# Projection weights in stretches of 512 columns: two units share four slots of the weight ring

### Which function is being tuned?

```python
def rmsnorm(x, g):
    return x * lax.rsqrt(jnp.mean(x * x, axis=-1, keepdims=True) + RMS_EPS) * g

# 1. token mixers; w_in is 1024 x 8192
proj = rmsnorm(h, norm_mix) @ w_in
q, k, v, cx, cb, cc, ga, gcv = jnp.split(proj, IN_SPLITS, axis=-1)
y_attn = stick_breaking_attention(heads(q), heads(k), heads(v))        # 16 heads
y_conv = cb * causal_short_conv(cc * cx, conv_w)
h = h + (sigmoid(ga) * (y_attn @ w_branch_attn) + sigmoid(gcv) * (y_conv @ w_branch_conv)) @ w_out

# 2. cross-attention; xattn_wq, xattn_wk are 1024 x 1024
xn, memn = rmsnorm(h, norm_xattn), rmsnorm(mem, norm_mem)
q, k, v = xn @ xattn_wq, memn @ xattn_wk, memn @ xattn_wv              # 4 heads of 256
h = h + softmax(q k^T / 16) v @ xattn_wo

# 3. experts; peer_w_query is 1024 x 2048
xn = rmsnorm(h, norm_ffn)
q = xn @ peer_w_query                                                  # 8 heads, 2 halves of 128
# top 16 of 128 keys for each half, top 16 of their 256 sums: expert_idx, gates
u = expert_u[expert_idx]                                               # 128 rows of 1024 per token
act = gelu(einsum('ced,cd->ce', u, xn))
h = h + einsum('ce,ced->cd', gates * act, expert_v[expert_idx])
return rmsnorm(h, norm_final)
```

### What was edited?

Two neighbouring units of the five kinds (n even and n + 1) now load together four slots of 256 rows by 512 columns, with `token_loads`; a run of memory is 2 KB. The even unit waits for all four slots, since each holds two of the eight row blocks; the odd unit finds them loaded. A slot is given back in the last job of the odd unit (`b` = 1), after the second of its two row blocks, the last slot by that job's end.

```diff
         CHUNK[unit] = len(LOADS)
         if kind in PAIRED and not (kind == "pq" and n == PH):
-            feature_loads(PAIRED[kind][0], PAIRED[kind][1] + 2 * n,
-                          ("first", 2 * FIRST[unit] + 2) if unit in FIRST else JOB[unit] + 1)
+            if n % 2 == 0:
+                token_loads(PAIRED[kind][0], PAIRED[kind][1] + 2 * n, JOB[(kind, h, n + 1)] + 1)
+            else:
+                CHUNK[unit] = CHUNK[(kind, h, n - 1)]
...
+            def half_of_wide(job, chunk, n, b, act):
+                wait_free(pe, job)
+                for k in range(KT):
+                    if k % 2 == 0 and b == 0 and n % 2 == 0:
+                        wait_load(pe, chunk + k // 2)
+                    w = wring[:, (chunk + k // 2) % RS, :].rearrange("p (k n) -> p k n", k=2)
+                    o = P * (2 * (n % 2) + b)
+                    mm = pe.matmul(bank(job)[:, 0:HN], w[:, k % 2, o:o + P], act[:, k, :],
+                                   start=(k == 0), stop=(k == KT - 1))
+                    if n % 2 and b and k % 2 and k < KT - 1:
+                        mm.then_inc(w_used, 1)
+                mm.then_inc(done(job), 1)
...
                 for b in range(2):
                     for k in range(KT):
-                        if k % 4 == 0 and b == 0 and i == 0:
-                            wait_load(pe, chunk + k // 4)
-                        w = wring[:, (chunk + k // 4) % RS, :].rearrange("p (k n) -> p k n", k=4)
-                        mm = pe.matmul(ps[:, b, P * i:P * (i + 1)], w[:, k % 4, P * b:P * (b + 1)],
+                        if k % 2 == 0 and b == 0 and i == 0:
+                            wait_load(pe, chunk + k // 2)
+                        w = wring[:, (chunk + k // 2) % RS, :].rearrange("p (k n) -> p k n", k=2)
+                        mm = pe.matmul(ps[:, b, P * i:P * (i + 1)], w[:, k % 2, P * b:P * (b + 1)],
                                        xT[:, k, P * i:P * (i + 1)], start=(k == 0), stop=(k == KT - 1))
-                        if i == HT - 1 and b == 1 and k == 3:
-                            mm.then_inc(w_used, 1)
...
                     for b in range(2):
-                        feature_job(job + b, chunk, b, memT if kind == "xk" else xT)
+                        half_of_wide(job + b, chunk, n, b, memT if kind == "xk" else xT)
...
                         for b in range(2):
-                            feature_job(job + b, chunk, b, xT)
+                            half_of_wide(job + b, chunk, n, b, xT)
```

### What did one profiled run look like?

How to read it: one execution, slowest core, us unless ns; L and a number is a source line. 1 busy time by engine, 2 the same in 40 slices (tenths; PEclk the granted TensorE clock), 3 DMA queues, 4 the chain that set the end, 5 groups by cost and what they waited for, 6 DMA issues and landing times.

```text
span 2013.6 us, 24000 instructions
## 1 busy us (share of the span) xinstructions
PE 1917.7 (95%) x9067; PEld 1230.9 (61%) x9067; DVE 1164.9 (58%) x2908; ACT 446.5 (22%) x1045; POOL 867.9 (43%) x786
## 2 busy tenths in 40 slices
PE   8999999999979999999998899999999889999998
PEld 7688886856866888885766565444445543333332
DVE  1022111012968888788889999877778764434321
ACT  2233211121202454221211454000013320111112
POOL 0000000000746333545647455744557776656653
PEclk9999999999989999999999899999999999999999
DMA  7533454434999977999899687999999999999997
GB/s 247 151 115 109 146 157 148 149 108 126 352 342 384 319 255 249 362 381 393 327 359 383 241 278 256 403 409 409 409 392 370 374 365 410 409 409 409 409 385 287
DMA packets 252439, 613.48 MB, mean 305 GB/s; under 512 B 18676, under 2 KB 121124, under 8 KB 252324
## 3 DMA queue, kind: packets, MB, share of 16 engines
q0 software_dynamic: 110592, 402.70, 52.9%
q1 hardware_dynamic: 141120, 208.17, 30.0%
q10 hardware_dynamic: 612, 1.07, 0.2%
HBM read 609.77 MB, written 2.10 MB: 304 GB/s over the span
## 4 chain that ended last, share of the span: by engine, by line
PE 67%; DMA 14%; DVE 9%; POOL 6%; issue 3%; ACT 2%; SPq 0%; POOLq 0%; DVEq 0%; ACTq 0%
PE ps L620 28%; PE ps L900 11%; PE ps L849 7%; DMA u_rows<-in_peer_u_dram,idx 7%; PE ps L635 7%; DVE u_rows L1400 4%; POOL u_rows L579 3%; PE ps L890 3%; PE ps L662 3%; POOL v_rows L593 3%; DMA v_rows<-in_peer_v_dram,idx_turned 2%; DMA wring<-in_peer_w_query_dram 1%; DMA wring<-in_w_in_dram 1%; PE ps L649 1%; PE ps L688 1%
## 5 line engine op out<-in xcount | busy, mean ns | idle before, releaser
L579 POOL DMA_INDIRECT u_rows<-in_peer_u_dram,idx x512 | 584.4, 1141 | 968.8 <-DVE idx L1386 504.7
L1400 DVE CUSTOM_DVE_ANT_0 u_rows<-u_rows,xn 128x1024 f32<-128x1024 f32 x512 | 620.7, 1216 | 187.2 <-DMA u_rows<-in_peer_u_dram,idx 184.4
L620 PE MATMUL ps<-xT,wring 128*128 128x256 f32 x2432 | 551.4, 385 | 25.7 <-DMA wring<-in_peer_w_query_dram 11.1
L620 PEld LDWEIGHTS ps<-xT,wring 128*128 128x128 f32 x2432 | 461.9, 192 | 93.9 <-DMA wring<-in_peer_w_query_dram 12.7
L900 PE MATMUL ps<-d_rows,gates 128*128 128x512 f32 x1024 | 455.2, 598 | 0.0
L900 PEld LDWEIGHTS ps<-d_rows,gates 128*128 128x128 f32 x1024 | 189.7, 190 | 265.0 <-issue 264.2
L849 PE MATMUL ps<-v_rows,diag 64*64 64x512 f32 x1928 | 235.6, 603 | 20.9 <-DMA v_rows<-in_peer_v_dram,idx_turned 18.7
L593 POOL DMA_INDIRECT v_rows<-in_peer_v_dram,idx x121 | 132.1, 1092 | 112.6 <-PE ps L849 89.1
L1095 ACT ACTIVATE diag<-ident,wgt 128x64 f32<-128x64 f32 x256 | 76.0, 336 | 419.0 <-PE ps L849 407.9
L849 PEld LDWEIGHTS ps<-v_rows,diag 64*64 64x64 f32 x1928 | 66.5, 133 | 151.8 <-issue 133.5
L890 PEld LDWEIGHTS ps<-hot_b,hot_a 128*128 128x128 f32 x1024 | 125.5, 198 | 50.7 <-issue 40.9
(11 more groups left out here) (204 smaller groups left out, 1755.8 us busy)
## 6 DMA issues: line engine op xcount, KB each, us to landing
wring<-in_w_in_dram SPq DMA_DIRECT2D x128, 512.0 KB, 4.7
d_rows<-in_peer_v_dram SPq DMA_DIRECT2D x128, 512.0 KB
wring<-in_peer_w_query_dram SPq DMA_DIRECT2D x32, 512.0 KB, 8.9
wring<-in_w_branch_conv_dram SPq DMA_DIRECT2D x16, 512.0 KB, 4.5
wring<-in_w_branch_attn_dram SPq DMA_DIRECT2D x16, 512.0 KB, 5.5
wring<-in_w_out_dram SPq DMA_DIRECT2D x16, 512.0 KB, 6.1
wring<-in_xattn_wq_dram SPq DMA_DIRECT2D x16, 512.0 KB, 6.4
wring<-in_xattn_wo_dram SPq DMA_DIRECT2D x16, 512.0 KB, 5.3
```

The costliest lines, as they stand in the source:

```text
L579: pool.indirect_dma_start(out=u_rows[:, n % URING, :], out_offset=None, in_=peer_u[0], in_offset=bass.IndirectOffsetOnAxis(ap=experts_of(g ...
L620: mm = pe.matmul(bank(job)[:, 0:HN], w[:, k % 4, P * b:P * (b + 1)], act[:, k, :], start=(k == 0), stop=(k == KT - 1))
L1400: dve.tensor_tensor_reduce(out=u, in0=u, in1=(xn2 if h else xn1)[:, i, :], scale=1.0, scalar=0.0, op0=ALU.mult, op1=ALU.add, accum_out=dot ...
```

### What were the times without the change?

| | before |
|---|---|
| time, median of 3 runs | 2017.12 us |
| profiled execution: its time, its span | 2015.38 us, 2013.6 us |
| TensorE busy (share of the span) | 1917.7 us (95%) |
| VectorE busy | 1164.9 us (58%) |
| HBM read, mean rate | 609.77 MB, 304 GB/s |
| all loads into `wring`, issue to landing, least / median / most | 3.2 / 4.7 / 29.4 us |
| 345 to 385 us (`xk` units, half 0): DMA share, rate | 0.51, 158 GB/s |
| 560 to 595 us (`q` and `k` units, half 1): TensorE busy, VectorE busy, DMA share | 24.0 us, 19.6 us, 1.03 |
| 958 to 986 us (`xq` units, half 1): what the chain of waits runs through | TensorE |
| 1030 to 1066 us (`pq` units, half 1): VectorE busy, DMA share | 35.4 of 36 us, 0.98 |
| 1066 to 1106 us (`pq` units, half 1): VectorE busy, DMA share | 39.4 of 40 us, 1.01 |

### What happened to the run time?

Change in run time: +2.4%.

The changed kernel takes 2066.66 us (median of 8 runs, 2057.76 to 2070.08) against 2017.24 us for the kernel before beside it: a ratio of 1.024, 95% interval 1.0219 to 1.026. The profiled execution took 2071.28 us.

A forecast was written before the change was run, and what follows sets the result against it. TensorE bounds these units in half 0; in half 1 it waits about 22 us for weights sharing full DMA engines with gathers. Terms -11, +6, +3, +2, -2 gave about -2 us: 2015 us, range 2002 to 2030.

The forecast's parts named there:

- the look-ahead in half 0: Half 0, pair boundaries: slots asked for 4.3 us ahead just suffice; 0 to 0.3 us lost at each of about 12.
- the loss at a boundary: Half 1, pair boundaries: at 3.8 us a slot plus some delay, 2 to 4.5 us lost at each of about 8.
- a gain: Half 1, q/k stage: faster weight loads could save up to 11 us of waiting, of which 6 is given back.
- The cross queries: Half 1, cross query: shorter look-ahead costs 2 to 4 us on the chain, entered as +3 in the sum.
- waits near the end of the expert queries: Half 1, end of expert queries: shortening this wait for weights is worth little, as VectorE is full there.
- The sharing of the queues: Half 1, weights beside gathers: queues alternate by packet; 2 KB packets at 85 ns raise weights from 81 to 137 GB/s.
- The way to the slower side: Half 1: every boundary costs the full 4.5 us while gathers also yield, some 2027 us; slower by over 0.2% had chance 0.35.

### Why was the prediction wrong?

**The measured cause.** The change leaves too little time between the return of a slot and the first use of its next load. Four of the six slots come back in the last 3.45 us of a pair's second unit, and the next pair's first unit wants all four of its own in its first 3.45 us; for two of them that is 4.3 us from return to use. In the cross-attention stage of half 0, where the DMA engines are more than half idle, the fourth slot landed 6.9 us after its return, and TensorE stopped. Waits for weights grew from 24.4 to 59.7 us. TensorE's busy time grew by 18.2 us for the same matmuls, with the mean granted clock down from 0.989 to 0.980 of full speed. With the same DMAs and ring, and the matmuls reordered so that slots come back earlier and are wanted later (about 8 us from return to use), the kernel took 2022.38 us instead of 2066.66; with an earlier return alone (6 to 7 us) it took 2038.07 us. With the slots of before and a return as late as in the change, but the late slots used a unit later (about 9.5 us), it took 2036.83.

**The step that failed: the look-ahead in half 0 was said to suffice, at 0 to 0.3 us at each of about 12 boundaries, 2 us in all.** It lost 31.6 of the 55.9 us between the two profiled executions: 4.3 in `q` and `k`, 11.9 in `xk` and `xq`, and 15.4 in the expert queries, whose four pairs are needed to make up the twelve (1.4 us of the 4.3 were lost before any reused slot was wanted). The prediction set 4.3 us against the least landing time in the trace, 3.2 us. But a late load has another issued just ahead of it: one of half 0 landed after 3.8 us and the next after 6.9; landings of 6.9 and 7.1 us stood on the chain. In the expert queries of half 0, by then beside the gathers, the fourth slots landed 10.1 and 10.2 us after issue, and waits for weights went from 1.1 to 11.2 us. The median of 4.7 us in the same row of the profile was already longer than the 4.3 us. The clock was missing too: in the `xk` and `xq` stage 6.6 us of waiting cost 11.9 us, as the granted clock averaged 0.95 there.

**In half 1 the loss at a boundary was sized at 2 to 4.5 us, and a gain was set against it.** Single waits were of that size (up to 4.0 us). For `q` and `k` 11 us of waiting was to be saved and 6 given back; what was given back ate up the whole, with waits of 11.0 us before and 11.3 after, and the stretch took 1.8 us more. The cross queries lost 10.9 us where 2 to 4 were forecast. A saving showed only once the look-ahead had been put back by the reordered matmuls: `q` and `k` of half 1, with the expert queries before them, then took 3.0 us less than before the change.

**That waits near the end of the expert queries are worth little, since VectorE is full there, held, but the new waits did not all come there.** In the changed kernel the chain leaves TensorE at 1114.3 us, and the 6.9 us that TensorE waits after that are not on it. With the reordered matmuls TensorE came out of the last expert queries 1.4 us before the kernel before, having been 9.2 us late after their third unit; it then waited 9.9 us for VectorE, and none of the gain was passed on. What the prediction set at nothing are the boundaries ahead of that: from `xo` to the third unit of the expert queries the changed kernel fell back by 11.4 us (49.2 to 60.6), and 6.7 us of the whole last stage remained at the end.

**The sharing of the queues was read rightly, and mattered less.** Before, 5975 gather packets and 6113 weight packets went through in the same stretch, and 1268 and 1270 from 560 to 575 us, turn by turn; a 2 KB packet was put at 85 ns, and it took 83. With the runs cut back to 1 KB under the changed order the kernel took 2093.61 us, 27 us more than with 2 KB; that kernel also issues two DMAs for each slot, and what each of the two costs was not separated. But the share counts only while the queue holds something: near the end of the expert queries the weights moved at 71 GB/s, less than the 80 before, with 2720 packets against 5304 of the gathers. The Trainium skill, page "DMA: Bandwidth & Descriptors", section "Queues, rings and completion order", says that each DMA engine goes round-robin between the queues it has work for; the trace agrees, with 1268 to 1270 when both had work, and 2720 to 5304 when the weight queue often had none.

**The way to the slower side was named**, every boundary of half 1 at its full cost, but priced at 2027 us: half 0's share and the clock's were left out of it.

**What stays open.** The stage between `v` and `wo` of half 1, where no unit was changed, took 5.0 us more in the changed kernel and 1.7 to 2.9 us more in the four other kernels measured. In the changed kernel 2.4 us of it are longer waits for the weights of its unchanged units (4.7 against 2.3); no run isolates why. With the reordered matmuls the kernel still took 4.4 us more than the kernel before beside it (2017.99 us); in it the waits for weights are shorter than before (22.2 us against 24.4), and the VectorE that TensorE waits for near the end had been late since the third unit of the expert queries. The wide slots were not tried with more than six of them.

### What carries over to other kernels?

Merging two consumers onto shared slots of a ring changes the time from a slot's return to its next use, and that must be reckoned against the landing of a load that has others issued just ahead of it, not against the best landing in the trace. Where it is too short, the order of the work inside the consumers is one remedy: taking each block for all its users before the next returned slots earlier with the same matmuls, and took this kernel from 2066.66 to 2022.38 us. A transfer that gets a larger share of a crowded queue gains nothing while it is not yet allowed to be issued. And time won on one engine counts only as far as the engine that is full takes it over: here TensorE won back 10.6 us in the last expert queries, and VectorE, which was full, passed none of it on.

### What was not expected of the hardware?

Landing got faster and waiting did not shrink: for the sixteen loads of `q` and `k` of the second half the median from issue to landing fell from 19.7 to 7.3 us, while TensorE's waits for them went from 11.0 to 11.3 us. The loads were issued later, and fewer of their own queue stood ahead of them.

A short stop cost nearly twice its length in one stage and only itself in another: in the cross-attention stage of the first half 6.6 us of waiting came with 5.3 us more busy time for the same 385 matmul instructions, the clock at its lower level (0.50, 1.2 GHz) around waits of 2.7 and 3.2 us; in the first stage, around waits of 1.5 and 0.9 us, the granted clock stayed at 1.00.
